# Encoder layer on 8 cores: the input norm's row spread by TensorE, and the second weight tile's load and cast moved

**Profile.** One profiled execution on the slowest core, in us unless ns is written; L12 is line 12 of the kernel. 1 busy time (PEld: TensorE's weight loads), 2 busy tenths in 40 slices (PEclk: granted clock), 3 DMA queues, 4 the chain that ended last, 5 costly groups with the idle time before them and its releaser, 6 DMA issues. The chain is left out here.

```text
span 1240.9 us, 20784 instructions; the slowest of 8 cores (1223.3 to 1240.9 us)
## 1 busy us (share of the span) xinstructions
PE 1121.2 (90%) x8454; PEld 1016.1 (82%) x8454; DVE 650.4 (52%) x1112; ACT 455.9 (37%) x929; POOL 215.3 (17%) x124
## 2 busy tenths in 40 slices
PE   3799999999898489999997999998997799996997
PEld 2688999999898379889896999998996477775775
DVE  4556745667566434466550254444454466665843
ACT  6554231212222133344432343333333556563312
POOL 1003120001001013131320222222120000002630
PEclk9898999999999689999999999998998799998999
DMA  6433111110011364535342455565443977553611
GB/s 174 117 86 101 63 63 36 36 35 29 31 36 42 96 147 126 136 118 157 98 128 71 172 158 158 157 208 162 155 146 112 259 219 242 167 177 92 198 51 55
DMA packets 99845, 149.35 MB, mean 120 GB/s; under 512 B 13055, under 2 KB 79791, under 8 KB 97575
## 3 DMA queue, kind: packets, MB, share of 16 engines
q1 hardware_dynamic: 99751, 148.03, 40.1%
HBM read 100.79 MB, written 37.11 MB: 111 GB/s over the span
## 5 line engine op out<-in xcount | busy, mean ns | idle before, releaser
L1110 PE MATMUL value_out<-value_hi,h_hi 128*128 128x256 f32 x512 | 151.4, 296 | 21.4 <-ACT value_hi L959 21.4
L1110 PE MATMUL value_out<-value_hi,h_lo 128*128 128x256 f32 x512 | 145.3, 284 | 0.0
L1110 PE MATMUL value_out<-value_lo,h_hi 128*128 128x256 f32 x512 | 145.2, 284 | 0.0
L1110 PEld LDWEIGHTS value_out<-value_hi,h_hi 128*128 128x128 f32 x512 | 97.9, 191 | 28.1 <-ACT value_hi L959 21.8
L112 PE MATMUL key_out<-h_hi,key_w_hi 128*128 128x416 f32 (+1 forms) x448 | 96.5, 359 | 18.5 <-ACT key_w_hi L159 18.5
L582 DVE SCALAR_TENSOR_TENSOR chan_acc<-chan_u,all_params,chan_acc 128x2096 f32<-128x2096 f32 (+1 forms) x48 | 105.5, 2197 | 1.7
L163 POOL TENSOR_TENSOR chan_w_lo<-chan_w_raw,chan_w_hi 128x1024 fp32r<-128x1024 f32 x20 | 51.3, 2567 | 316.9 <-ACT chan_w_hi L159 316.9
L112 PE MATMUL chan_out<-h_hi,chan_w_hi 128*128 128x416 f32 (+2 forms) x480 | 104.6, 360 | 1.3 <-ACT chan_w_hi L159 1.3
L112 PEld LDWEIGHTS key_out<-h_hi,key_w_hi 128*128 128x128 f32 x448 | 84.7, 193 | 22.4 <-issue 11.1
L112 PE MATMUL chan_out<-h_lo,chan_w_hi 128*128 128x416 f32 (+2 forms) x480 | 101.2, 353 | 0.0
L1110 PEld LDWEIGHTS value_out<-value_hi,h_lo 128*128 128x128 f32 x512 | 98.0, 191 | 2.4 <-issue 2.4
(11 more groups left out here) (239 smaller groups left out, 2026.7 us busy)
## 6 DMA issues: line engine op xcount, KB each, us to landing
key_w_raw<-w_tiles SPq DMA_DIRECT2D x24, 512.0 KB, 5.1
chan_w_raw<-w_tiles SPq DMA_DIRECT2D x20, 512.0 KB, 3.9
s_v<-value_staged SPq DMA_DIRECT2D x36, 256.0 KB, 3.0
s_k_by<-key_k SPq DMA_DIRECT2D x8, 1152.0 KB, 4.6
key_swapped<-key_plain SPq DMA_DIRECT2D x160, 52.0 KB, 2.0
win_v<-s_v SPq DMA_DIRECT2D x8, 1024.0 KB
out_raw<-w_out SPq DMA_DIRECT2D x16, 512.0 KB, 3.4
value_rows<-s_rows SPq DMA_DIRECT2D x32, 169.0 KB
```

Of the source, the lines that this page charges most:

```text
L1110: last = nc.tensor.matmul(bank, h[:, k, cut], w[:, k, :], start=k == 0 and w is hi and h is h_hi and i % 2 == 0, stop=k == KT - 1 and w is ...
```

**Starting point.**

| what | before |
|---|---|
| time, median of 3 runs | 1246.22 us (1242.78 to 1316.41) |
| time of the profiled execution | 1243.05 us |
| its span, slowest core (core 1) | 1240.9 us |
| span of the 8 cores | 1223.3 to 1240.9 us |
| busy: PE, DVE, ACT, POOL | 1121.2, 650.4, 455.9, 215.3 us |
| DMA issued, whole span | 149.35 MB, mean 120 GB/s |

**Reference program.**

```python
def rms_norm(x, g):
    xf = x.astype(jnp.float32)
    xf = xf * lax.rsqrt(jnp.mean(xf * xf, axis=-1, keepdims=True) + EPS)
    return (xf * g.astype(jnp.float32)).astype(x.dtype)

def encoder(x, w_in, ..., norm_in, w_out, norm_f):
    h = rms_norm(x, norm_in[layer])            # x: (positions, 1024)
    proj = h @ w_in[layer]                     # float32
    q, k, v, z_attn, z_ssd, xbc, dt_f, dt_b = jnp.split(proj, split_at, axis=-1)
    y_ssd = ssd_branch(z_ssd, xbc, dt_f, dt_b, ...)   # conv, two scans, gate, norm
    y_attn = attention_branch(q, k, v, z_attn)        # three dilated windows
    x = x + jnp.concatenate([y_ssd, y_attn], axis=-1) @ w_out[layer]
    return rms_norm(x, norm_f)
```

**Change tried.** The norm's row is loaded as one row of 4 KB, right behind tile 0 of x, and no longer by a DMA that repeats it over 104 partitions. VectorE sets a row of ones, and two matmuls (ones by the row) write the row to all 104 partitions of a PSUM tile of two banks, which later serves as m0 and m1; VectorE's normalizing instruction reads it from there. Epsilon counts on the identity's semaphore, and ScalarE begins with a wait for both and one small root before the first square. Weight tile 1 is fetched behind x tile 7, not 11, and its cast stands at the last dt group, not at the second group. The other tables share one semaphore.

```diff
-        st, m0, m1, m2 = (mem.psum(n) for n in ("st", "m0", "m1", "m2"))
+        st, m2, gain_ps = mem.psum("st"), mem.psum("m2"), mem.psum("m01", (P, D))
+        m0, m1 = gain_ps[:, 0:D // 2], gain_ps[:, D // 2:D]
...
-        gain = by_side[:, :, :, :].rearrange("p d s n -> p (d s n)")[0:Q, :]
+        gain_row = by_side[:, :, :, :].rearrange("p d s n -> p (d s n)")[0:1, :]
+        ones_row = xw[0][:, :, :].rearrange("p j n -> p (j n)")[0:1, 0:Q]
...
                 if t == 0:
+                    sp.dma_start(gain_row, t_in["norm_in"]).then_inc(gain_in, 16)
+                    sp.dma_start(c["eps"][:, :], t_in["eps"]).then_inc(ident_in, 16)
                     sp.dma_start(c["mats"][:, 0:P], t_in["mats"][:, 0:P]).then_inc(ident_in, 16)
-                    sp.dma_start(c["eps"][:, :], t_in["eps"]).then_inc(gain_in, 16)
-                    sp.dma_start(gain, t_in["norm_in"].to_broadcast([Q, D])).then_inc(gain_in, 16)
                 if t == 3:
                     sp.dma_start(dt_raw[:, :, :], t_in["w_dt"]).then_inc(dt_w_in, 16)
                     weights.fetch(sp, 0)
+                if t == 7:
+                    weights.fetch(sp, 1)
                 if t == 11:
-                    weights.fetch(sp, 1)
-                    sp.dma_start(c["mats"][:, P:CONST_W], t_in["mats"][:, P:CONST_W]).then_inc(mats_in, 16)
+                    sp.dma_start(c["mats"][:, P:CONST_W], t_in["mats"][:, P:CONST_W]).then_inc(tables_in, 16)
...
-                if t == 0:
-                    act.wait_ge(gain_in, 32)
                 nc.scalar.activation(root[0:n, i:i + 1], ssum[0:n, i:i + 1], ACT.Sqrt, scale=1.0 / D,
                                      bias=c["eps"][0:n, :]).then_inc(rooted, 1)
...
+            act.wait_ge(ident_in, 32)
+            nc.scalar.activation(root[:, SIX - 1:SIX], c["eps"][0:Q, :], ACT.Sqrt)
             statistics(0)
...
-                if g == 0 and unit.number >= 1:
-                    weights.high(act, unit.number, out_ready)
+                if number == dt_end or g == 0 and unit.number >= 2:
+                    weights.high(act, unit.number if number > dt_end else 1, out_ready)
...
-                nc.vector.scalar_tensor_tensor(x_t[i][0:n, :], x_t[i][0:n, :], rinv[0:n, i:i + 1], gain[0:n, :],
+                nc.vector.scalar_tensor_tensor(x_t[i][0:n, :], x_t[i][0:n, :], rinv[0:n, i:i + 1], gain_ps[0:n, :],
                                                ALU.mult, ALU.mult).then_inc(normed, 1)
 
-            dve.wait_ge(gain_in, 32)
+            nc.vector.memset(ones_row, 1.0).then_inc(ones_set, 1)
+            dve.wait_ge(gain_spread, 1)
             normalize(0)
...
-            pe.wait_ge(ident_in, 16)
+            pe.wait_ge(gain_in, 16)
+            pe.wait_ge(ones_set, 1)
+            for half in range(2):
+                at = slice(half * D // 2, (half + 1) * D // 2)
+                last = nc.tensor.matmul(gain_ps[0:Q, at], ones_row, gain_row[:, at], start=True, stop=True)
+            last.then_inc(gain_spread, 1)
+            pe.wait_ge(ident_in, 32)
```

More of the change, by code:

```diff
@@ L233, in channel_phase @@
         zs_stored = mem.ring("zs_stored", 2)
-        dt_in, dt_folded, dt_steps, dt_act, sums_ready, rows_turned, rows_out = mem.sems(
-            "dt_in", "dt_folded", "dt_steps", "dt_act", "sums_ready", "rows_turned", "rows_out")
+        dt_folded, dt_steps, dt_act, sums_ready, rows_turned, rows_out = mem.sems(
+            "dt_folded", "dt_steps", "dt_act", "sums_ready", "rows_turned", "rows_out")
         dt_chan = acc[0:2 * DTW, 0:SLOTS]
@@ L261, in channel_phase @@
         x_in = mem.ring("x_in", SIX)
-        gain_in, summed, rooted, inverted, normed, h_turned, high, split = mem.sems(
-            "gain_in", "summed", "rooted", "inverted", "normed", "h_turned", "high", "split")
-        ident_in, mats_in, tables_in = mem.sems("ident_in", "mats_in", "tables_in")
+        gain_in, ones_set, gain_spread, summed, rooted, inverted, normed, h_turned, high, split = mem.sems(
+            "gain_in", "ones_set", "gain_spread", "summed", "rooted", "inverted", "normed", "h_turned", "high", "split")
+        ident_in, tables_in = mem.sems("ident_in", "tables_in")
         halves, half_k = 2, KT // 2
@@ L316, in _ @@
                     weights.fetch(sp, 0)
+                if t == 7:
+                    weights.fetch(sp, 1)
                 if t == 11:
-                    weights.fetch(sp, 1)
-                    sp.dma_start(c["mats"][:, P:CONST_W], t_in["mats"][:, P:CONST_W]).then_inc(mats_in, 16)
+                    sp.dma_start(c["mats"][:, P:CONST_W], t_in["mats"][:, P:CONST_W]).then_inc(tables_in, 16)
             for name in ("params", "flags", "side"):
                 sp.dma_start(c[name][:, :], t_in[name]).then_inc(tables_in, 16)
-            sp.dma_start(bias[:, :], t_in["dt_bias"].to_broadcast([Q, DTW])).then_inc(dt_in, 16)
-            sp.dma_start(rate[:, :], t_in["a_log"].to_broadcast([Q, DTW])).then_inc(dt_in, 16)
+            sp.dma_start(bias[:, :], t_in["dt_bias"].to_broadcast([Q, DTW])).then_inc(tables_in, 16)
+            sp.dma_start(rate[:, :], t_in["a_log"].to_broadcast([Q, DTW])).then_inc(tables_in, 16)
             stored_zs = 0
@@ L455, in _ @@
                 if number == dt_end + 2:
-                    act.wait_ge(dt_in, 32)
+                    act.wait_ge(tables_in, 16 * 6)
                     nc.scalar.activation(rate[:, :], rate[:, :], ACT.Exp).then_inc(dt_act, 1)
@@ L488, in softplus @@
                 step(nc_v.memset(z, 0.0))
-                dve.wait_ge(dt_in, 32)
                 dve.wait_ge(dt_folded, 1)
@@ L634, in _ @@
                                             h_hi[:, cut, h_slots(t)].bitcast(F32), ALU.subtract).then_inc(split, 1)
-            dve.wait_ge(tables_in, 16 * 3)
+            dve.wait_ge(tables_in, 16 * 6)
             softplus()
@@ L651, in fold_dt @@
             def fold_dt():
-                pe.wait_ge(mats_in, 16)
+                pe.wait_ge(tables_in, 16 * 6)
                 pe.wait_ge(taken, dt_end + 1)
```

**Outcome.** The edit saved 0.9% of the run time.

The kernel after took 1232.26 us (median of 6 runs, 1231.19 to 1236.46); its ratio to the kernel before is 0.991, with a 95% interval of 0.9888 to 0.9931, which puts the kernel before at some 1243.4 us (1232.26 / 0.991) and the gain at 11.2 us (8.6 to 13.9). The profiled execution took 1231.19 us. The ratio leaves disturbed executions out, while the median of the kernel before that was taken beside it, 1281.32 us over six runs, holds three of them.

The account below looks back on a forecast made before the run. TensorE, busy 90% of the span, was taken to bound the kernel, so the opening's waits count in full: 2.5 + 6 + 2 = 10.5 us off core 1, giving 1235 us, range 1225 to 1244.

Parts of the forecast that it names:

- the prediction's sum: Opening stage, core 1: 2.5 us for the norm's row, 6 for the weight tile's wait, 2 for slow products; 10.5 us.
- The claim that the rest of the kernel passes the gain on: After the first 90 us: what TensorE loses in the opening is not won back later.
- the step that gave the gain to the load four tiles sooner and to the cast at the end of the round: Opening, weight tile 1: earlier load and later cast, in ScalarE's 3.15 us idle, remove the wait; 6 us.
- the step that took the sum off core 1: Whole kernel: core 1 is slowest, core 6 stands 17.6 us below, so other cores hide little of 10.5 us.
- The norm's row, 2.5 us forecast: Start of opening: ScalarE's 5.4 us wait shrinks by only about 2.5 us, since following x tiles are not all there.
- the two spreading matmuls: Start of opening: they and the memset fit under the load of tile 0; no time counted for them.
- The wait for the weight tile, 6 us forecast: Opening, weight tile 1: ScalarE's 6.3 us wait and TensorE's 6.6 us for the copy behind go; 6 us.
- The clock: Two dt products after the pause, 3.01 and 2.98 us against 1.71 and 1.67 later: 2 of 2.6 us go.
- all three terms: Opening, core 1: norm's row 2.5 us, weight tile's wait 6 us, slow dt products after the pause 2 us.
- The way to the other side: Opening: 512 KB and identity wait delay tiles some 3 us each, stall moves to x loads; 1251 us.

**Why the prediction's sum came out, and which of its steps failed.**

The main cause of the gain is that ScalarE no longer waits for weight tile 1 ahead of the copy that TensorE needs, and what takes this wait away is the load of the tile, issued four x tiles sooner. Before, ScalarE reached the cast of that tile 5.5 us before it had landed (mean of the cores, 6.3 us on core 1), and the copy that frees the PSUM bank for TensorE stood behind the cast in ScalarE's program order, so TensorE stood too. With the weight tile's part of the change alone the folding of dt, which ends the opening, began at 81.2 us and not 88.4, and the kernel took 0.9927 of its time. With the norm's row alone it began at 86.4 us, with both at 78.1, and the kernel took 0.991 (0.9888 to 0.9931). These starts are means of the eight cores of one execution each; the start of the first products, in four executions with the same code up to there, differed by 0.8 us.

- The time. Forecast: 1235 us, 10.5 us saved, all in the opening. Measured: 1232.26 us, and 10.2 us saved in the opening in the mean of the cores. The forecast was counted from 1246.22 us; the ratio puts the kernel before at some 1243.4 us, and 10.5 us off that would be 1232.9. The claim that the rest of the kernel passes the gain on is borne out by the ratio, 11.2 us (8.6 to 13.9). The rest took 1144.3 us before and 1142.9 us after in the two profiled executions, but 1142.8 to 1153.3 us in five executions of other variants, so two executions alone could not show it.
- Failed: the step that gave the gain to the load four tiles sooner and to the cast at the end of the round, in ScalarE's idle time, together. With the load sooner and the cast at its old place the folding began at 78.0 us, as after the whole change. The early load does it all. With the cast later and the load at its old place it began at 82.0 us: the weight tile's 512 KB then stand ahead of x tile 12. On four cores ScalarE waited 2.6 to 3.7 us for that tile, the third products ran at the low clock (3.03 us for eight that took 1.72 to 1.75 on the others), and the folding began at 83.3 to 86.8 us; on the other four it began at 78.2 to 79.5 us. The Trainium skill, "DMA: Bandwidth & Descriptors", section "Rules for kernel authors", has for overlapping a DMA with compute to issue it early and to wait for it late; here the early half carried the gain, 8.4 us against 4.5 us for the late half alone.
- Failed: the step that took the sum off core 1 because it was the slowest, with core 6 17.6 us below it, and concluded that other cores hide little. Core 4 stood only 1.0 us below core 1 (1239.9 and 1240.9 us), so a gain on core 1 alone would have been hidden almost whole. Which core is slowest also changes from execution to execution: core 1 fell by 26.1 us to 1214.8 us, of which only 13.95 us are the opening's, and it lay between 1214.8 and 1234.7 us in the six executions after; core 6 rose by 2.3 us although its own opening was 4.7 us shorter. The sum came out because the opening got shorter on all eight cores (by 4.7 to 14.0 us).
- The norm's row, 2.5 us forecast and not the 5.4 us of ScalarE's wait, because the x tiles behind it are not there either. The first products came 3.0 us sooner. The reason was right, the size a guess: the two waits it was read from, 5.4 and 1.5 us, give 3.9. Shown by the run in which the repeated row was put back into the queue with nobody waiting for it: the first products began at 26.5 us (23.9 without it, 26.9 before the change). So the row cost by its 416 KB ahead of x, not by the wait that the profile names. The Trainium skill, "DMA: Bandwidth & Descriptors", section "Queues, rings and completion order", says that each DMA engine consumes the descriptors of a queue in ring order; this trace agrees, with the square of tile 4 at 20.0 us behind the extra DMA and at 17.3 us without it.
- Two things around the row were left out or wrong. The change also removes a table load of 1.28 us on ScalarE between the first square and the first root, for which the forecast had no term; in the run with the row put back it is gone as well, and no gain of its own shows. And the two spreading matmuls did not fit under the load of tile 0: on core 1 they ended at 8.11 us, when the square of that tile, itself held back until 6.83 us, was already done.
- The wait for the weight tile, 6 us forecast: the first and second products came 5.8 us closer together.
- The clock, mis-sized. Forecast: 2 of the 2.6 us that two slow products cost. On core 1 the second dt products, both together, took 5.8 us before and 3.2 us after (from the first one's start to the second one's end), with a granted clock of 0.85 from 25 to 50 us before and 1.00 after; the 5.8 us follow the pause of 6.6 us. In the mean of the cores 1.4 us are left at the third products, so for the eight cores this term was sized 0.6 us too high. The Trainium skill, "TensorE: Matmul & The Clock Gate", section "What's actually happening", has the array at 1.2 GHz when idle and at 2.4 GHz when busy; the trace agrees, with 3.01 us for the eight products behind the pause and 1.71 us for the same eight without one.
- Luck in the sum. Its terms were read from core 1, where the opening got 13.95 us shorter: 3.4 us up to the first products, 7.3 up to the second, 3.1 up to the third and 0.2 behind. For that core all three terms were too small. They come near the mean of the eight cores, 3.0, 5.8 and 1.4 us, which the prediction had not read, and there the misses of the row and of the clock nearly cancel.
- The way to the other side (the 512 KB ahead of x tiles 8 and 9, and the identity ahead of the first square, cost 3 us each) did not come: the square of tile 8 began 12.8 us behind that of tile 4 after and 12.9 us before, in the mean. On core 1 the weight tile was issued at 14.67 us and tile 8, which waits for its buffer, at 17.47 us; that this lead is the reason was not tried. The identity does hold the first square back, to 6.83 us from 4.88 us on core 1, and the opening is shorter all the same.
- The parts don't add up exactly: 1.9 us and 7.1 us alone, 10.2 us together. With the late load left in place, a sooner start seems to turn partly into a longer wait for the weight tile (6.1 us in the mean, 5.5 before); the 1.2 us that are missing are not far above the 0.8 us by which executions of the same code differ.

**What to carry to other kernels.**

Where an engine waits for a load, look at what stands behind that wait in its program order: here a cast whose result nobody needed until all five rounds were over held back the copy that another engine needed at once. Issue the load in an earlier gap of the queue first, and look then whether moving the waiting instruction still brings anything: here it brought nothing more. When a wait for a small table is named ahead of a long load, count the bytes that it puts in front of the rest and not the wait. With the wait gone and the 416 KB left in the queue, the first products began at 26.5 us, within the 26.4 to 26.9 us of the two kernels that had both; with the bytes gone too they began at 23.9 us. And before a sum is taken off the slowest core, look at the one just below it, and read the same terms on all cores.

**What the runs showed of the hardware.**

- Two float32 matmuls of the kernel (four instructions in the profile) that spread a row of 1024 over 104 partitions from one partition took 3.7 us near the start, and ended only about 0.3 us before VectorE's first reciprocal on core 1, the first instruction that waits for them (4.37 + 3.74 = 8.11 us; the reciprocal began at 8.39 us).

```profile
4.37 3.74 PE L751 MATMUL chan_m<-chan_by_side,chan_xw 1*104 1x512 f32 x4 [4.37 <-DMA chan_by_side<-norm_in]
```

- SyncE's own list ran later with the repeated row in the queue: the four x loads that begin with tile 4 started to issue at 6.8 us before and at 5.2 us after in the mean of the cores, and at 6.4 us with the row put back. It is not so on every core: on core 1 they started at 8.06 us before, and at 5.00 us in the run with the row in the queue and the weight tile's part alone.
- From the folding to the end, the same code took 1137.3 to 1150.0 us on different cores of the profiled executions before and after, a spread larger than the gain. What sets it was not tried.
